# Pauses between GpSimd's page gathers, index pages asked for early, and the second norm's division moved into the scale of exponentials and gelus

**Profile.** One profiled execution on the slowest core, in us unless ns is written; L12 is line 12 of the kernel. 1 busy time (PEld: TensorE's weight loads), 2 busy tenths in 40 slices (PEclk: granted clock), 3 DMA queues, 4 the chain that ended last, 5 costly groups with the idle time before them and its releaser, 6 DMA issues.

```text
span 1088.4 us, 11127 instructions
## 1 busy us (share of the span) xinstructions
PE 949.7 (87%) x3276; PEld 483.4 (44%) x3276; DVE 719.0 (66%) x1790; ACT 391.6 (36%) x1127; POOL 380.6 (35%) x410
## 2 busy tenths in 40 slices
PE   4999999998999999999998877777877777777787
PEld 2457877654777655554454322222222222222222
DVE  1366879886547877677667888888864444444544
ACT  2112313111303554445455344344343333333332
POOL 0374051771001333443334333333333333333330
PEclk9999999998999999999999999999999999999999
DMA  9854262984535999999999999999999999999994
GB/s 365 356 203 156 78 228 90 349 296 182 196 139 223 419 415 420 420 420 421 422 420 421 422 421 421 422 422 421 422 421 422 422 421 422 420 422 420 422 422 163
DMA packets 52497, 380.06 MB, mean 349 GB/s; under 512 B 7139, under 2 KB 7315, under 8 KB 11094
## 3 DMA queue, kind: packets, MB, share of 16 engines
q0 software_dynamic: 46016, 312.90, 69.9%
q1 hardware_dynamic: 6134, 66.11, 15.6%
q10 hardware_dynamic: 288, 0.35, 0.1%
HBM read 377.75 MB, written 1.59 MB: 349 GB/s over the span
## 4 chain that ended last, share of the span: by engine, by line
DMA 44%; PE 37%; DVE 12%; ACT 4%; issue 3%; POOL 0%; DVEq 0%; SPq 0%; ACTq 0%; POOLq 0%
DMA big<-peer_uv,oT 40%; PE twoD L950 7%; PE twoD L952 6%; PE twoA L591 5%; PE twoA L889 4%; PE twoA L569 3%; DVE big L1581 3%; PE twoD L829 3%; DMA big<-weight_rows 3%; DVE best L1578 3%; DVE big L1834 2%; PE twoD L817 1%; DMA r<-peer_uv,oT 1%; ACT big L1271 1%; ACT oT L1268 1%
## 5 line engine op out<-in xcount | busy, mean ns | idle before, releaser
L1064 POOL DMA_INDIRECT big<-peer_uv,oT x259 | 244.7, 945 | 492.6 <-PE twoD L952 370.8
L950 PE MATMUL twoD<-big 128*128 128x512 f32 x518 | 283.6, 629 | 99.9 <-ACT big L1271 99.8
L1834 DVE CUSTOM_DVE_ANT_0 big<-big,twoA 128x1024 f32<-128x1024 f32 x146 | 178.2, 1221 | 144.2 <-DMA big<-peer_uv,oT 142.9
L952 PE MATMUL twoD<-big 128*128 128x512 f32 x518 | 265.0, 593 | 0.0
L950 PEld LDWEIGHTS twoD<-big 128*128 128x128 f32 x518 | 83.3, 189 | 271.8 <-ACT big L1271 239.6
L1266 ACT ACTIVATE oT<-oT 128x1 f32<-128x1 f32 x288 | 58.2, 202 | 348.5 <-DVE oT L1834 344.7
L1834 DVE CUSTOM_DVE_ANT_0 big<-big,twoD 128x1024 f32<-128x1024 f32 x113 | 137.9, 1220 | 68.4 <-DMA big<-peer_uv,oT 67.5
L952 PEld LDWEIGHTS twoD<-big 128*128 128x128 f32 x518 | 98.7, 191 | 124.5 <-issue 124.5
L1271 ACT ACTIVATE big<-ctab,oT 128x128 f32<-128x128 f32 x288 | 115.6, 401 | 9.5
L591 PE MATMUL twoA<-hT,big 128*128 128x288 f32 x448 | 113.1, 409 | 0.0
L591 PEld LDWEIGHTS twoA<-hT,big 128*128 128x128 f32 x448 | 83.6, 190 | 25.9 <-issue 4.2
(11 more groups left out here) (338 smaller groups left out, 1003.7 us busy)
## 6 DMA issues: line engine op xcount, KB each, us to landing
big<-weight_rows SPq DMA_DIRECT2D x24, 2048.0 KB, 10.8
big<-weight_rows SPq DMA_DIRECT2D x8, 1024.0 KB, 5.3
big<-peer_uv,oT POOLq DMA_INDIRECT x259, 22.8
r<-weight_rows SPq DMA_DIRECT2D x1, 2048.0 KB, 12.2
big<-weight_rows SPq DMA_DIRECT2D x1, 1312.0 KB, 14.3
xT<-token_rows SPq DMA_DIRECT2D x1, 1152.0 KB, 8.0
out_y_prompt<-r SPq DMA_DIRECT2D x2, 512.0 KB, 8.1
r<-key_rows,key_at POOLq DMA_INDIRECT x40, 5.8
```

What stands on the lines that cost most here:

```text
L950: pe.matmul(acc[0][:, :], diag[j % NDG], row[:, 0:512], start=(s == 0), stop=(s == SLOTS[t] - 1), skip_group_check=True)
L952: mm = pe.matmul(acc[1][:, :], diag[j % NDG], row[:, 512:D], start=(s == 0), stop=(s == SLOTS[t] - 1), skip_group_check=True)
L1064: pool.indirect_dma_start(pairs[home[i]], None, peer_uv, bass.IndirectOffsetOnAxis(ap=eidx[:, t, s:s + 1], axis=0)).then_inc(row_in[home[i ...
L1834: dve.tensor_tensor_reduce(out=row, in0=row, in1=h2tok[t][:, :], scale=1.0, scalar=0.0, op0=ALU.mult, op1=ALU.add, accum_out=dots[:, t, s: ...
```

**Starting point.**

- time, median of 3 runs: 1089.51 us (1087.07, 1089.51, 1537.76)
- the profiled execution, its time: 1090.21 us
- its span in the trace: 1088.4 us
- granted TensorE clock, mean: 0.993
- busy: PE, DVE, ACT, POOL: 949.7, 719.0, 391.6, 380.6 us
- DMA, over the span: 380.06 MB, 349 GB/s

**Computes.**

```python
h = _modulate(_rmsnorm(x, norm_w), shift, scale)              # both norms
ki_past = pool_ki[page_table].reshape(db, past, IDX_DIM)      # index pages, 8 a sequence
_, sel = lax.top_k(score, topk)                               # keys picked by the index scores
ks = jnp.where(in_past, pool_k.reshape(-1, N_KV_HEADS, HEAD_DIM)[rows], take_new(k_new, ns))   # key pages, then value pages

q = (hb @ w_q).reshape(PEER_BLOCK, PEER_HEADS, 2, PEER_QDIM // 2)        # hb: the second norm's output
s = jnp.einsum('thpd,phkd->thpk', q, sub_keys)
s1, i1 = lax.top_k(s[:, :, 0], PEER_TOPK)                     # and the same for s2, i2
cand = s1[..., :, None] + s2[..., None, :]
top_s, top_pos = lax.top_k(cand, PEER_TOPK)
g = jax.nn.softmax(top_s, axis=-1)
act = jax.nn.gelu(jnp.einsum('thkd,td->thk', u_tab[e], hb))
return jnp.einsum('thk,thkd->td', g * act, v_tab[e])          # 128 experts a token, 8 KB each (u and v)
```

**Change tried.**

- The parts of the constant table that the page addresses need are moved to its front, which is loaded first. VectorE works out the addresses ahead of the first norm, and not after it.
- GpSimd starts the index pages when the addresses and the eight blocks of the first norm are there, and after every four gathers it waits until they have landed. Sequence 4's key pages are no longer asked for right behind them, but after those of 5 and 6. For the keys of 5, 6 and 4 it waits after every fourth gather, for those of 0 to 3 and 7 after every eighth.
- The second norm no longer divides by the deviation. The tokens are scaled, and the shift is multiplied by the deviation and added in one instruction a block, so that everything behind it is larger by the token's deviation. Its reciprocal is turned to the token-by-row layout and given as the scale of the exponentials (the gates) and of the gelus. The shift that ScalarE did for the second 128 tokens is in VectorE's instruction now.

```diff
+CONST_FIRST = P + NSM + 1 + 1 + NPG + 1 + 2 + 1
@@ tensor
             score_unit(0)
             turn_h2(0)
+            b = A.open(pe)
+            for tt in range(2):
+                pe.matmul(b[:, 8 * tt:8 * tt + 8], rstd[:, COLS[tt]:COLS[tt] + P], ident[:, 0:8], start=True, stop=True)
+            for r in range(4):
+                mm = pe.matmul(b[32 * r:32 * r + 32, 16:24], rstd[:, SEQ:TOK], ident[:, 0:8], start=True, stop=True)
+            A.close(mm)
@@ gpsimd
-            def fetch_keys(b):
+            def fetch_keys(b, pause):
                 for g in range(NPG):
                     fetch(keys_of(b)[:, g * PAGE:(g + 1) * PAGE], key_rows, key_at[:, NPG * b + g:NPG * b + g + 1], k_landed[b])
+                    if (g + 1) % pause == 0:
+                        pool.wait_ge(k_landed[b], 16 * (g + 1))
             pool.wait_ge(page_rows_ready, 1)
+            pool.wait_ge(h_ready, DC)
             for b in range(NB):
                 for q in range(4):
                     fetch(ibT[:, b, q, :], index_rows, index_at[:, 4 * b + q:4 * b + q + 1], i_landed[b])
-            fetch_keys(4)
+                pool.wait_ge(i_landed[b], 16 * 4)
...
             pool.wait_ge(*scored[0])
-            fetch_keys(5)
-            fetch_keys(6)
+            for b in (5, 6, 4):
+                fetch_keys(b, 4)
             pool.wait_ge(*attended[0])
             for b in range(KB):
-                fetch_keys(b)
+                fetch_keys(b, 8)
             pool.wait_ge(a_ready, 1)
-            fetch_keys(NB - 1)
+            fetch_keys(NB - 1, 8)
@@ scalar
-                L.tell(act.activation(g, g, ACT.Exp), exp_done, wait=False)
+                if n == 0:
+                    act.wait_ge(token_scale_ready, 1)
+                L.tell(act.activation(g, g, ACT.Exp, scale=token_scale[:, 8 * t:8 * t + 1]), exp_done, wait=False)
...
-                L.tell(act.activation(w, w, ACT.Gelu_apprx_tanh))
+                L.tell(act.activation(w, w, ACT.Gelu_apprx_tanh, scale=token_scale[:, 8 * t:8 * t + 1]))
...
-            for c in range(4):
-                shift_rest(c)
             copy_scores()
-            for c in range(4, DC):
-                shift_rest(c)
+            b = A.take(act)
+            L.tell(act.activation(std_row, b[:, 0:24], ACT.Copy), std_turned)
@@ vector
             dve.wait_ge(sd_ready, 2)
-            L.tell(dve.reciprocal(rstd[:, 0:P], rstd[:, 0:P]))
-            for c in range(DC + 1):
-                if c < DC:
-                    L.tell(tt(hT[:, c, 0:P], hT[:, c, 0:P], rstd[:, 0:P], ALU.mult), wait=False)
-                if c:
-                    L.done_but(1 if c < DC else 0)
-                    L.tell(ts(hT[:, c - 1, 0:P], hT[:, c - 1, 0:P], modT[:, 23 + c, 0:1], None, ALU.add), h_ready, wait=False)
-            L.tell(dve.reciprocal(rstd[:, P:TOK], rstd[:, P:TOK]))
+            L.done_but(0)
+            def shifted(c, a, e, done):
+                L.tell(dve.scalar_tensor_tensor(hT[:, c, a:e], rstd[:, a:e], modT[:, 24 + c, 0:1], hT[:, c, a:e], ALU.mult, ALU.add),
+                       done, wait=False)
             for c in range(DC):
-                L.tell(tt(hT[:, c, P:TOK], hT[:, c, P:TOK], rstd[:, P:TOK], ALU.mult), h_scaled, wait=False)
-            dve.wait_ge(h_scaled, DC)
+                shifted(c, 0, P, h_ready)
             hs = hT[:, :, SEQ:TOK].rearrange("p c (b s) -> p c b s", s=NS)
-            L.tell(tt(hs, hs, modT[:, 24:24 + DC, 1:9].unsqueeze(3).broadcast_to([P, DC, NB, NS]), ALU.add), h_ready)
+            L.tell(tt(shifts, modT[:, 24:24 + DC, 1:9].unsqueeze(3).broadcast_to(wide),
+                      rstd[:, SEQ:TOK].rearrange("p (b s) -> p b s", s=NS).unsqueeze(1).broadcast_to(wide), ALU.mult))
+            L.tell(tt(hs, hs, shifts, ALU.add), h_ready)
+            for c in range(DC):
+                shifted(c, P, SEQ, h_rest)
...
             first_eight()
+            dve.wait_ge(std_turned, 1)
+            L.tell(dve.reciprocal(token_scale, std_row), token_scale_ready)
```

More of the change, by code:

```diff
@@ L48 @@
 Z_K, Z_V, Z_QI, Z_KI, Z_WI = C_K - C_ATT, C_V - C_ATT, C_QI - C_ATT, C_KI - C_ATT, C_WI - C_ATT
[L51 to L54, removed]
+CONST_PARTS = [("ident", P), ("sum4", NSM), ("eps", 1), ("low", 1), ("page16", NPG), ("row", 1), ("half64", 2), ("low64", 1),
+               ("cos", 3 * 32), ("sin", 3 * 32), ("causal0", P), ("causal1", 2 * P), ("newbias", NSM), ("rep", 2 * P),
+               ("repT", 2 * NSM), ("headsel", NH), ("iota", PTOP)]
+CONST_FIRST = P + NSM + 1 + 1 + NPG + 1 + 2 + 1
 def const_table():
@@ L352, in layer_program @@
         wsel = sb("wsel", [P, 2, NSM])
+        std_row, token_scale = wsel[:, 0, 0:24], wsel[:, 1, 0:24]
         cuts = [0]
@@ L383, in layer_program @@
         sub_landed, exp_done = sem("sub_landed"), sem("exp_done")
-        h2_ready, h_scaled, h_rest = sem("h2_ready"), sem("h_scaled"), sem("h_rest")
+        h2_ready, h_rest = sem("h2_ready"), sem("h_rest")
         v_landed = sem("v_landed")
@@ L410, in layer_program @@
         routed = sem("routed")
+        std_turned, token_scale_ready = sem("std_turned"), sem("token_scale_ready")
         row_in = [sem(f"row_in{i}") for i in range(ALL_ROWS)]
@@ L1277, in copy_query @@
                 act.sem_inc(a_free, 1)
-            def shift_rest(c):
-                act.wait_ge(h_scaled, c + 1)
-                L.tell(act.activation(hT[:, c, P:SEQ], hT[:, c, P:SEQ], ACT.Identity, bias=modT[:, 24 + c, 0:1]), h_rest, wait=False)
             for j in range(2):
                 copy_query(j, 0, P)
-            for c in range(4):
-                shift_rest(c)
             copy_scores()
-            for c in range(4, DC):
-                shift_rest(c)
+            b = A.take(act)
+            L.tell(act.activation(std_row, b[:, 0:24], ACT.Copy), std_turned)
+            act.sem_inc(a_free, 1)
             L.tell(act.activation(nmax[:, 0:1], ident[:, 0:1], ACT.Exp))
@@ L1339, in free @@
                 dve.sem_inc(d_free, 1)
+            dve.wait_ge(in_ident, 16)
+            dve.wait_ge(in_pages, 16)
+            page_of = stat[:, 0:NB * NPG].rearrange("p (b g) -> p b g", g=NPG)
+            L.tell(cp(stat[:, 0:NB * NPG], pages[:, :]))
+            L.tell(tt(page_of, page_of, cv["page16"].unsqueeze(1).broadcast_to([P, NB, NPG]), ALU.mult))
+            L.tell(dve.tensor_reduce(nmax[:, :], page_of, AX, ALU.add))
+            L.tell(ts(page_rows[:, :], nmax[:, :], cv["low"][:, 0:1], None, ALU.add), wait=False)
+            L.tell(cp(stat[:, 0:NB * NPG], pages[:, :]))
+            L.tell(ts(key_at[:, :], stat[:, 0:NB * NPG], float(PAGE), cv["row"][:, 0:1], ALU.mult, ALU.add), wait=False)
+            pair_of = stat[:, 0:NB * NPG].rearrange("p (c v) -> p c v", v=2)
+            L.tell(tt(pair_of, pair_of, cv["half64"].unsqueeze(1).broadcast_to([P, NB * 4, 2]), ALU.mult))
+            L.tell(dve.tensor_reduce(rsum[:, 0:2, :].rearrange("p a b -> p (a b)"), pair_of[:, 0:16], AX, ALU.add))
+            L.tell(ts(index_at[:, 0:16], rsum[:, 0:2, :].rearrange("p a b -> p (a b)"), cv["low64"][:, 0:1], None, ALU.add))
+            L.tell(dve.tensor_reduce(rsum[:, 0:2, :].rearrange("p a b -> p (a b)"), pair_of[:, 16:32], AX, ALU.add))
+            L.tell(ts(index_at[:, 16:32], rsum[:, 0:2, :].rearrange("p a b -> p (a b)"), cv["low64"][:, 0:1], None, ALU.add), page_rows_ready)
             dve.wait_ge(consts_ready, 4)
@@ L1377, in _ @@
             L.tell(cp(rep_bf[:, :], cv["rep"][0:NSM, :]), wait=False)
[L1378 to L1391, removed]
             L.tell(dve.memset(stat[:, 0:30], 1.0))
@@ L1679, in _ @@
             dve.wait_ge(sd_ready, 2)
-            L.tell(dve.reciprocal(rstd[:, 0:P], rstd[:, 0:P]))
-            for c in range(DC + 1):
-                if c < DC:
-                    L.tell(tt(hT[:, c, 0:P], hT[:, c, 0:P], rstd[:, 0:P], ALU.mult), wait=False)
-                if c:
-                    L.done_but(1 if c < DC else 0)
-                    L.tell(ts(hT[:, c - 1, 0:P], hT[:, c - 1, 0:P], modT[:, 23 + c, 0:1], None, ALU.add), h_ready, wait=False)
-            L.tell(dve.reciprocal(rstd[:, P:TOK], rstd[:, P:TOK]))
+            L.done_but(0)
+            def shifted(c, a, e, done):
+                L.tell(dve.scalar_tensor_tensor(hT[:, c, a:e], rstd[:, a:e], modT[:, 24 + c, 0:1], hT[:, c, a:e], ALU.mult, ALU.add),
+                       done, wait=False)
             for c in range(DC):
-                L.tell(tt(hT[:, c, P:TOK], hT[:, c, P:TOK], rstd[:, P:TOK], ALU.mult), h_scaled, wait=False)
-            dve.wait_ge(h_scaled, DC)
+                shifted(c, 0, P, h_ready)
             hs = hT[:, :, SEQ:TOK].rearrange("p c (b s) -> p c b s", s=NS)
-            L.tell(tt(hs, hs, modT[:, 24:24 + DC, 1:9].unsqueeze(3).broadcast_to([P, DC, NB, NS]), ALU.add), h_ready)
+            shifts = sq[:, 0:DC * NSM].rearrange("p (c b s) -> p c b s", c=DC, s=NS)
+            wide = [P, DC, NB, NS]
+            L.tell(tt(shifts, modT[:, 24:24 + DC, 1:9].unsqueeze(3).broadcast_to(wide),
```

(1 more changed line is left out.)

**Outcome.** The edit cost 1.8% of the run time.

The changed kernel takes 1108.31 us (median of 8 runs, 1105.75 to 1109.01), the kernel before 1089.09 us beside it; the ratio is 1.0175, 95% interval 1.0163 to 1.0188. That is 19 us slower, outside the range forecast. The spans of the two profiled executions are 1106.7 and 1088.4 us, 18.3 us apart. The kernel before had one slow run of 1537.76 us, which came back in none of its later runs and is left out of the ratio.

The account below looks back on a forecast made before the run. From about 360 us the DMA engines are full with expert rows, which the change leaves alone. The norm gains 2.2 us, both kinds of pause lose 1 us: 1088.3 us, 8 times in 10 between 1084.5 and 1093.

Parts of the forecast that it names:

- Eight index batches of 3.75 + 3.5 + 0.3, rather more while weights load, end at about 97 us: GpSimd's index gathers, started at 35.5 us, end just before TensorE wants the last at 98.2 us.
- The strongest way to be slower: Both ties lost: index pages by 3 us and value pages by 5 us, passed on in full by TensorE: 1095 us.
- The key pauses: Key batches end at about 265 us; last values land near 278 to 279, wanted at 278.1; 1 us loss for both pauses.
- The norm: Between deviation and query matmuls: they start 1.2 us earlier, end about 2.5 us earlier, less 0.3 us for turning: 2.2 us gained.
- What it is worth is how much earlier or later the first rows are asked for: The change is worth the shift in asking for the first expert rows (347.8 us in the timeline); the remaining time stays.

Follow-up runs that it names:

- the run whose front was otherwise as before: The changed kernel without its eight waits between the index gathers, the pauses between key gathers kept: 1090.71 us, ratio 1.0026 to the kernel before.

**Why the prediction was wrong.**

**The main cause.** The eight pauses between the index gathers make the index pages late for TensorE, which stops 10.5 us for them and then runs 3.7 us longer at the lower granted clock. With these pauses alone taken out the kernel took 1090.71 us, 0.26% over the kernel before (0.10 to 0.42%), where the full change is 1.75% over it: 16 of the 19 us. In a kernel that has no key pauses, the same index pauses cost 13 us (1101.03 us with them, 1.07% over the kernel before; 1087.65 us without, 0.13% under it).

**The step that failed: "Eight index batches of 3.75 + 3.5 + 0.3, rather more while weights load, end at about 97 us".** In it 3.75 us are the issues of four gathers, 3.5 us the landing of the last and 0.3 us the restart; the "rather more" came to about 1 us in all. They ended at 110.2 us. The issues took nearly what was forecast (31.5 us for 30), the landings with the restarts did not (42 us for 30). The 3.5 us was the median of all 32 gathers of the kernel before, many of them issued late, when the DMA engines were half idle; asked for 4 us earlier and without a pause the median was already 5.0 us. A pause waits for the last gather of its batch: issue to landing took 7.05 us in the first batches, beside weight transfers, and 2.4 us where none ran. The batches took 11.2, 11.0, 10.9, 7.5, 9.7, 6.4, 11.0 and 6.2 us, 74 us in all and not 60. The same profile of before gave a warning of this. Of the gathers issued between 38 and 60 us, with the DMA engines 85% busy, the slowest landed after 6.7 us:

```profile
DMA to landing us min/median/max: 2.5/4.2/6.7
```

Against a need at 98.2 us the forecast had put a slack of 1 us on a sum of eight waits, which is no slack at all. "The strongest way to be slower" named this tie and gave it 3 us; it was 12. The Trainium skill, page "DMA: Bandwidth & Descriptors", section "Anatomy of one DMA — SWDGE (gpsimd) path", has a fixed cost of about 2.0 us for such a transfer. The 2.4 us here are near it where the DMA engines were 12 to 17% busy (88 to 94 and 104 to 112 us); the 7 us beside weights are not. The same page of the Trainium skill, section "Queues, rings and completion order", has each DMA engine take turns between its queues packet by packet; no run here shows how long one packet waits.

**That it is lateness and not the pause in itself** was tried from both sides. With four index pauses for eight, the last pages landed at 87 us and the time was that of the kernel before (ratio 0.9992, 0.9981 to 1.0003). With all eight, but asked for at 17 us and not at 36 us, they landed at 94 us, TensorE did not stop, and the ratio fell from 1.0107 to 1.0022: 9 of the 13 us came back. Of the 3.8 us that stayed against no pauses, one was lost at the front, where the early gathers made TensorE wait for weights (2.13 us for 0.25), and some 2 us were a lower clock in the sample logits of that execution. Asking at 36.2 us for 40.4 was early by 4 us; the pauses took 33 us back.

**A stop of TensorE costs more than its length.** This was not in the sum. Behind the 10.5 us, 26 index matmuls took 3.62 us where 32 had taken 1.93, and the granted clock was 0.77 of the full one on the mean of 90 to 120 us (1.00 before), and 0.50 from 103 to 114 us; the loss was 14.25 us when it recovered. The Trainium skill, "TensorE: Matmul & The Clock Gate", section "What's actually happening", describes such a gate with two levels, 1.2 and 2.4 GHz; the trace agrees, with 0.50 and 1.00 of the full clock. An index matmul took 0.14 us behind the stop (3.62 / 26) and 0.06 us ahead of it (1.93 / 32).

**The key pauses: forecast to tie with the need for the values behind them, at 1 us for both kinds of pause.** With the index on time, the trace kept the tie as the forecast had it: the last value gather was issued at 271.5 us and landed at 277.9 us, and the values began at 278.0 us. The runs did not keep the price: with no index pauses the key pauses cost 4.2 us (1.0026 against 0.9987 of the kernel before). In the changed kernel the keys could begin only at 161.0 us and not at 146.7, and the values' pages landed at 294.9 us: TensorE waited 3.5 us for them and ran its first 64 matmuls in 3.00 us for 1.95. Taking the key pauses out there gave back 7.4 us (1.0175 to 1.0107), some 2 us of it a clock granted earlier in the logits. Where the 4.2 us went no trace shows: the profiled run with key pauses alone was the shortest of its ten and had a span of 1087.1 us, 0.3 us over that without any pause. Its values had 0.1 us to spare, and where a run missed that TensorE would wait; that this is where the time went is possible and not shown.

**The norm: about the size forecast at the first rows, by other terms, and less at the end.** Forecast were 2.2 us: query matmuls that begin 1.2 us earlier and end 2.5 us earlier, less 0.3 us for turning the deviation. In the run whose front was otherwise as before, the 32 matmuls began 0.8 us nearer to the deviation, took 3.58 us for 4.81 and ended 1.9 us earlier. Turning the deviation took 0.6 us, but behind the first scores, where it holds up no ask for the first rows. And 0.4 us came that were not in the sum: before, ScalarE's copy of the first scores stood behind its shifts (it began at 342.64 us, 0.4 us after the scores were done), and these are gone. So the first expert rows were asked for 2.3 us earlier, and that this is near 2.2 is in part luck. Only five rows can be asked for then. The sixth needs the buffer of the first query weights, and TensorE gives it back 1.2 us earlier, since it turns the deviation in between. At the last row 1.4 us were left. Without any pauses the kernel is 0.13% faster than before (0.01 to 0.25%), 1.4 us. "What it is worth is how much earlier or later the first rows are asked for" did not hold: a lead at the first rows did not reach the end in full. The lead at the sixth row does not settle it either: it was 3.3 us in the execution without pauses, 1.6 us at the last row, and 1.2 and 1.4 us in the one with key pauses. What takes or gives the difference was not tried. The scale of the gelus costs 0.09 us each on ScalarE and nothing that shows at the end: without it the kernel took 1088.06 us, with it 1087.65.

**The sum over again**, in us: index pauses and the clock behind them +14.3; sample logits and late values, with their clock, +4.2 net (18.45 at the second norm); norm -1.1 at the sixth row. That makes 17.35 at the sixth row. Most of the later rows lag by 18.2 to 18.6 us (16.9 to 20.2 in all), the last one by 18.3, and the spans by 18.3. What added the last 1 us in the loop was not tried.

**What to carry to other kernels.**

A wait between transfers costs the slowest landing of its batch under the load of that moment, not the median of transfers that overlap: read the maximum in the window where the pauses will stand, multiply by their number, and hold the end against the first use of the data. As an estimate from the rows here, eight batches of 3.75 + 6.7 + 0.3 from 36.2 us would have ended at 122 us; the 110 us measured lie between that and the 97 us by the median. A queue may be paused where what it fetches lands well ahead of its use (here 11 us were enough). Four pauses for eight cost nothing that shows; an earlier ask brought back 9 of 13 us and delayed weights at the front. A gain ahead of a loop with a ring of buffers is not what it moves the first row: here 2.3 us at the first row were 1.2 us at the first row that must wait for a buffer.

**What the runs showed of the hardware that was not expected.**

- A gather of 64 KB by GpSimd lands 2.4 us after its issue when the DMA engines are 12 to 17% busy and up to 7.1 us after it while 2 MB weight transfers run, in one kernel, at one issue rate (mostly 0.94 us each, 0.30 us apart).
- Waiting between gathers did not make the slowest landing shorter: in the kernel without pauses the longest landing of an index gather was 7.0 us, with pauses after every fourth 7.1 us.
- TensorE's clock in the sample logits is granted differently in executions of nearly the same program: the 16 matmuls of their second half took 1061 ns each in the kernel before (from 268.6 us) and 592 ns without pauses (from 268.4 us). That put the first expert row 2.2 us earlier than in the kernel that differs only in the gelu's scale (343.4 against 345.6 us), and 0.4 us of it were left at the last row. TensorE had stood 5.1 us ahead of the logits in the four executions in which nearly all of them took 1061 ns, and 3.4 us in the other four, in which eight or more of the 32 took less; whether the one causes the other was not tried.
